# Gate and up products of a chunk, issued in turn into two PSUM banks, in a mixture-of-experts encoder kernel

## The chip, the cores and the metric

The kernel runs on one NeuronCore of a Trainium2 chip. The metric is the device time of one execution in microseconds. Three executions of the kernel before took 4074.81, 4079.47 and 4080.29 us; their median, 4079.47 us, is the time before. One more execution, of 4076.3 us, was recorded by the profiler, and all rows below are of that one.

## The reference, cut to what matters

The program is one encoder layer (projections, dilated attention, a state-space scan, a router, sixteen experts, two layer norms) over 512 and 1024 tokens of width 1024. The change lies in the experts:

```
aff = softmax(h @ w_router);  gate_vals, tok_idx = top_k(aff.T, cap)     # per sequence
xg  = h[tok_idx]                                                         # 16 experts
hid = silu(xg @ w_gate) * (xg @ w_up)                                    # width 2816
out = (hid @ w_down) * gate_vals
y   = zeros_like(h).at[tok_idx].add(out)
```

An expert takes 64 tokens of the short sequence and 128 of the long one, together 192 columns (`CAP` in the code). All weights are float32.

## The kernel before, in words

Seven stages follow one another; the sixth, `stage_experts` (line 1326), is most of the time. It keeps float32 accuracy by splitting each operand x into a rounded part hi and a remainder lo, and by adding three products: hi·hi, hi·lo and lo·hi. The tokens lie in SBUF as 384 columns, 192 of hi beside 192 of lo. `product` (line 1466) therefore issues two matmuls for one 128×128 weight tile: the tile's hi part against all 384 columns, and its lo part against the first 192. Both add into the same PSUM bank.

The 2816 hidden units of an expert are worked off in 22 chunks of 128. For one chunk `gate_up` (line 1470) sums over the 8 tiles of the model width: first all 16 matmuls of the gate projection into one bank (`gu[s][:, 0, :]`), then all 16 of the up projection into the next bank (`gu[s][:, 1, :]`). Chunks alternate between two such pairs of banks (`s` = 0, 1). After the 22 chunks, `down` (line 1478) works off 8 steps of 22 pairs for the output.

The weights come as granules: one granule holds the gate (or the up) weights of a chunk. There are four buffers, two per chunk parity. SyncE waits until a buffer was split (`lo_done`) and then starts the DMA of the granule two chunks later into it (line 1404). ScalarE rounds the granule to `whi` (line 1578) when its DMA has landed, VectorE subtracts to get `wlo` (line 1629) and increments `lo_done`. ScalarE and VectorE each work in an order written out by hand (`part_`, lines 1580 and 1632). After TensorE has ended chunk k (`gran_mm`), ScalarE copies the lo columns out of PSUM, VectorE adds them to the hi columns, ScalarE splits the gate granule of chunk k+2, computes silu, splits the up granule of chunk k+2, and so on; VectorE follows it. So both granules of chunk k+2 are split while TensorE works on chunk k+1.

In the kernel before, TensorE waits for the gate granule of a chunk ahead of the 16 gate matmuls and for the up granule ahead of the 16 up matmuls (line 1473). The first four chunks of an expert also carry the transposes of the next expert's tokens and of the last expert's output rows (lines 1491 to 1516). GpSimd gathers the tokens of coming experts and scatters the rows of the last one with its own DMA queue (lines 1416 to 1434).

The chunk numbers in this text count from 0 to 21 within an expert, and the experts from 0 to 15.

Of the kernel before, what the change touches and what calls it, by code (L numbers as in the profile page):

```python
# [24 lines left out]
KD = D // P  # L25
# [13 lines left out]
CAP = sum(CAPS)  # L39
# [1286 lines left out]
def stage_experts(nc, dram, res):  # L1326
# [11 lines left out]
    GR = 2 * STEPS  # L1338
    PAIRS = FCH // 2
    with ExitStack() as ctx:  # L1340
        m = Mem(nc, ctx, "moe")
        raw = [m.sb(f"raw{c}", [P, HALF, P]) for c in range(4)]
        whi = [m.sb(f"whi{c}", [P, HALF, P], F32R) for c in range(4)]
        wlo = [m.sb(f"wlo{c}", [P, HALF, P], F32R) for c in range(4)]
# [4 lines left out]
        xgT = [m.sb(f"xgT{q}", [P, KD, 2 * CAP], F32R) for q in range(2)]  # L1349
# [7 lines left out]
        gu = [m.ps(f"gu{s}", [P, 2, 512]) for s in range(2)]  # L1357
# [6 lines left out]
        lo_done = m.sem("lo_done")  # L1364
        gran_mm = m.sem("gran_mm")
# [23 lines left out]
        def experts(eng, body):  # L1389

            body(0, 0, True, False)
            with eng.Fori(0, EXPERTS // 2 - 1) as ee:
                for q in range(2):
                    body(2 * ee + 1 + q, 1 - q, False, False)
            body(EXPERTS - 1, 1, False, True)

        @block.sync
        def _(sp):
            sp.dma_start(ident[:], dram["ident"]).then_inc(const_in, 16)
            with sp.Fori(0, EXPERTS) as e:  # L1400
                with sp.Fori(0, PAIRS) as mm:
                    for c in range(4):
                        sp.wait_ge(lo_done, GR * e + 4 * mm + c + 1)
                        sp.dma_start(raw[c][:, 0:KD, :].rearrange("p k n -> p (k n)"),
                                     dram["w_gu"][bass.ds(2 * FCH * e + 4 * mm + c, 1), :, :].rearrange("u p n -> p (u n)")).then_inc(raw_in[c], 16)
                with sp.Fori(0, KD // 2) as mm:
                    for c in range(4):
                        sp.wait_ge(lo_done, GR * e + 2 * FCH + 4 * mm + c + 1)
                        sp.dma_start(raw[c][:].rearrange("p k n -> p (k n)"),
                                     dram["w_dn"][bass.ds(2 * KD * e + 4 * mm + c, 1), :, :].rearrange("u p n -> p (u n)")).then_inc(raw_in[c], 16)  # L1410
# [37 lines left out]
        @block.tensor  # L1448
        def _(pe):
            def fill_tokens(e, b):  # L1450

                for j in range(2):
                    k = 2 * b + j
                    pe.transpose(tr[b % 2][:, CAP * j:CAP * j + NS], xg[0][:, P * k:P * k + P], ident[:])
                    mm = pe.transpose(tr[b % 2][:, CAP * j + NS:CAP * j + CAP], xg[1][:, P * k:P * k + P], ident[0:NP_, 0:NP_])
                mm.then_inc(tok_fill, 1)

            def fill_rows(b):

                pe.sem_inc(held_pe, 1)  # L1460
                lo, hi = (0, NS) if b < 2 else (NS, CAP)
                for j in range(4):
                    mm = pe.transpose(tr[b % 2][0:hi - lo, P * j:P * j + P], oT[:, 4 * (b % 2) + j, lo:hi], ident[:])
                mm.then_inc(row_fill, 1)

            def product(out, c, i, x, start, stop):
                pe.matmul(out[:, 0:2 * CAP], whi[c][:, i, :], x, start=start, stop=False)  # L1467
                return pe.matmul(out[:, 0:CAP], wlo[c][:, i, :], x[:, 0:CAP], start=False, stop=stop)  # L1468

            def gate_up(e, k, s, q):  # L1470
                pe.wait_ge(summed, FCH * e + k + 1)
                for a in range(2):
                    pe.wait_ge(lo_done, 4 + GR * e + 2 * k + a + 1)
                    for i in range(KD):
                        mm = product(gu[s][:, a, :], 2 * s + a, i, xgT[q][:, i, :], i == 0, i == KD - 1)
                    mm.then_inc(gran_mm, 1)

            def down(e, j, s):
                pe.wait_ge(dsummed, KD * e + j + 1)
                for a in range(2):  # L1480
                    pe.wait_ge(hid_lo, FCH * e + HALF * (a + 1))
                    pe.wait_ge(lo_done, 4 + GR * e + 2 * FCH + 2 * j + a + 1)
                    for i in range(HALF):
                        mm = product(dn[s][:], 2 * s + a, i, hid[:, HALF * a + i, :], a == 0 and i == 0, a == 1 and i == HALF - 1)
                    mm.then_inc(gran_mm, 1)

            def body(e, q, first, last):
                pe.wait_ge(tok_done, 4 * e + 4)
                gate_up(e, 0, 0, q)
                if not last:  # L1490
                    pe.wait_ge(xg_in, 32 * e + 64)
                    pe.wait_ge(row_done, 4 * e + 3)
                    fill_tokens(e + 1, 0)
                    pe.wait_ge(row_done, 4 * e + 4)
                    fill_tokens(e + 1, 1)
                gate_up(e, 1, 1, q)
                if not last:
                    pe.wait_ge(tok_done, 4 * e + 5)
                    fill_tokens(e + 1, 2)
                    pe.wait_ge(tok_done, 4 * e + 6)  # L1500
                    fill_tokens(e + 1, 3)
                gate_up(e, 2, 0, q)
                if not first:
                    pe.wait_ge(dsummed, 2 + KD * e)
                    if last:
                        pe.wait_ge(row_done, 4 * e + 4)
                    else:
                        pe.wait_ge(tok_done, 4 * e + 8)
                    fill_rows(0)
                    fill_rows(1)  # L1510
                gate_up(e, 3, 1, q)
                if not first:
                    pe.wait_ge(row_done, 4 * e + 5)
                    fill_rows(2)
                    pe.wait_ge(row_done, 4 * e + 6)
                    fill_rows(3)
                with pe.Fori(2, PAIRS) as mm:
                    for s in range(2):
                        gate_up(e, 2 * mm + s, s, q)
                with pe.Fori(0, KD // 2) as mm:  # L1520
                    for s in range(2):
                        down(e, 2 * mm + s, s)

            pe.wait_ge(const_in, 16)
            pe.wait_ge(xg_in, 32)
            for b in range(4):
                if b >= 2:
                    pe.wait_ge(tok_done, b - 1)
                fill_tokens(0, b)
            experts(pe, body)  # L1530
            pe.wait_ge(dsummed, 2 + KD * EXPERTS)
            for b in range(4):
                pe.wait_ge(row_done, 4 * EXPERTS + 3 + b)
                fill_rows(b)
# [346 lines left out]
```

## Time and profile before

| | |
|---|---|
| median of three executions | 4079.47 us |
| the profiled execution | 4076.3 us, of which the span of the trace is 4074.6 us |
| TensorE matmul, weight load | busy 92% and 80% of the span |
| VectorE, ScalarE, GpSimd | 59%, 44%, 10% |
| granted TensorE clock | 0.954 of full over the span |
| DMA | 684.02 MB, mean 168 GB/s |

A row of a timeline gives the start in us from the span's start, the duration, the engine, the line, the operation, the tiles as out<-in, and the shapes; behind it in brackets the idle time of the engine before it and what ended that. PE is a matmul, PEld the load of its weight tile, which runs beside other matmuls; DVE is VectorE, ACT is ScalarE. Matmuls are pipelined, so their recorded durations overlap, and the distance from start to start is what is read. A busy share of TensorE near 100% therefore says that it had something in hand all the time and not that it could go no faster.

### The profile page before, as it was taken

Reading aid. Unit: us, or ns where it says so; the run is one execution under the profiler, and the core shown is the slowest. Engines: PE = TensorE matmul, PEld = TensorE weight load, DVE = VectorE, ACT = ScalarE, POOL = GpSimd, SP = SyncE. Lnnn points to the kernel's source line nnn. Section 1 sums busy time; section 2 is a strip of 40 time slices with the busy share of each in tenths; the row PEclk is TensorE's granted clock in tenths of the full one; section 3 lists DMA queues with packets and bytes.
Section 4 is the critical chain, followed back from the end, with each engine's and each line's share of the span. In section 5 each row is a group of like instructions: output and inputs, shape, how many; then the busy total and the mean of one; then the engine's idle time right before and its main releaser. Section 6 shows DMA issues by size and latency. Waiting matters only on the chain. (4 is left out here: it accounts for less than half of the span.)

```text
span 4074.6 us, 67375 instructions
## 1 busy us (share of the span) xinstructions
PE 3754.2 (92%) x22676; PEld 3265.2 (80%) x22676; DVE 2404.7 (59%) x3406; ACT 1779.1 (44%) x2808; POOL 417.7 (10%) x365
## 2 busy tenths in 40 slices
PE   8999969989699179999999999999999999999992
PEld 3444458866445169999999999999999999999991
DVE  2300036668734766766766667667667667666665
ACT  1200024531112045655655656556556556556550
POOL 0000012214233000000000000000000000000005
PEclk9999989988699579999999999999999999999996
DMA  5111132101222057777767767767777777676774
GB/s 201 62 49 39 41 78 58 43 20 36 85 84 77 21 182 225 235 223 232 231 219 244 222 214 251 221 216 247 223 226 235 223 231 230 220 241 215 223 243 151
DMA packets 219764, 684.02 MB, mean 168 GB/s; under 512 B 34305, under 2 KB 70817, under 8 KB 218433
## 3 DMA queue, kind: packets, MB, share of 16 engines
q1 hardware_dynamic: 201328, 614.95, 47.4%
q0 software_dynamic: 14576, 53.67, 4.8%
q10 hardware_dynamic: 3808, 14.75, 0.9%
q8 instruction: 28, 0.46, 0.0%
q14 instruction: 24, 0.19, 0.0%
HBM read 636.10 MB, written 47.19 MB: 168 GB/s over the span
## 5 line engine op out<-in xcount | busy, mean ns | idle before, releaser
L1467 PE MATMUL moe_gu<-moe_xgT,moe_whi 128*128 128x384 f32 x5632 | 1627.6, 362 | 2.9 <-DVE moe_wlo L1629 2.9
L1468 PE MATMUL moe_gu<-moe_xgT,moe_wlo 128*128 128x192 f32 x5632 | 1431.0, 254 | 0.0
L1629 DVE TENSOR_TENSOR moe_wlo<-moe_raw,moe_whi 128x1024 fp32r<-128x1024 f32 (+1 forms) x960 | 1262.3, 1329 | 270.2 <-ACT moe_whi L1578 269.6
L1578 ACT CAST moe_whi<-moe_raw 128x1024 fp32r<-128x1024 f32 (+1 forms) x960 | 1071.2, 1133 | 27.1 <-DMA moe_raw<-in_w_gu 27.0
L1468 PEld LDWEIGHTS moe_gu<-moe_xgT,moe_wlo 128*128 128x128 f32 x5632 | 1077.4, 191 | 0.0
L1467 PEld LDWEIGHTS moe_gu<-moe_xgT,moe_whi 128*128 128x128 f32 x5632 | 1058.8, 188 | 5.1 <-issue 3.0
L1467 PE MATMUL moe_dn<-moe_hid,moe_whi 128*128 128x384 f32 x2816 | 812.2, 362 | 15.8 <-DVE moe_wlo L1629 11.9
L1468 PE MATMUL moe_dn<-moe_hid,moe_wlo 128*128 128x192 f32 x2816 | 712.8, 253 | 0.0
L1467 PEld LDWEIGHTS moe_dn<-moe_hid,moe_whi 128*128 128x128 f32 x2816 | 528.5, 188 | 23.2 <-DVE moe_wlo L1629 15.7
L1468 PEld LDWEIGHTS moe_dn<-moe_hid,moe_wlo 128*128 128x128 f32 x2816 | 537.8, 191 | 0.0
L1636 DVE TENSOR_TENSOR moe_guv<-moe_gu,moe_part 128x384 f32<-128x384 f32 x352 | 196.0, 557 | 295.7 <-ACT moe_part L1586 278.5
L177 PE MATMUL prj_ps<-prj_wtm,prj_xt 128*128 128x512 f32 (+1 forms) x960 | 352.0, 525 | 1.0 <-ACT prj_raw L212 1.0
L1586 ACT COPY moe_part<-moe_gu 128x384 f32<-128x384 f32 x352 | 168.1, 478 | 417.5 <-PE moe_gu L1468 414.5
L177 PEld LDWEIGHTS prj_ps<-prj_wtm,prj_xt 128*128 128x128 f32 x960 | 168.3, 190 | 185.5 <-issue 185.5
L1431 POOL DMA_INDIRECT tmp_acc<-moe_og_s,moe_srow_s x16 | 25.8, 1613 | 2290.4 <-ACT moe_og_p L1615 2290.4
L1589 ACT COPY moe_dpart<-moe_dn 128x192 f32<-128x192 f32 x128 | 40.8, 319 | 422.1 <-PE moe_dn L1468 422.1
L1642 DVE TENSOR_TENSOR moe_oT<-moe_dn,moe_dpart 128x192 f32 (+1 forms) x128 | 45.8, 358 | 240.8 <-ACT moe_dpart L1589 239.4
L1600 ACT CAST moe_hid<-moe_prod 128x192 f32 (+1 forms) x352 | 124.2, 353 | 142.0 <-DVE moe_prod L1648 141.4
L149 PE MATMUL prj_ps<-prj_xT,prj_wfm 128*128 128x512 f32 x384 | 167.8, 600 | 11.0 <-DMA prj_xT<-in_xT 11.0
L1088 PE MATMUL mix_po<-mix_wout,mix_mT 128*128 128x512 f32 x384 | 175.0, 616 | 1.3 <-DVE mix_r L1221 1.3
L149 PEld LDWEIGHTS prj_ps<-prj_xT,prj_wfm 128*128 128x128 f32 x384 | 73.9, 193 | 104.0 <-issue 104.0
L440 PE MATMUL att_o<-att_v,att_pT 128*128 128x64 f32 x1280 | 153.5, 271 | 0.0
(216 smaller groups left out, 3181.9 us busy)
## 6 DMA issues: line engine op xcount, KB each, us to landing
moe_raw<-in_w_gu SPq DMA_DIRECT2D x704, 512.0 KB, 4.2
moe_raw<-in_w_dn SPq DMA_DIRECT2D x256, 704.0 KB, 5.7
att_raw<-tmp_qkT SPq DMA_DIRECT2D x32, 384.0 KB, 7.4
prj_wtm<-in_w_in ACTq DMA_DIRECT2D x1, 8192.0 KB, 23.1
prj_xT<-in_xT SPq DMA_DIRECT2D x3, 2048.0 KB, 14.3
tmp_xbc<-prj_xbc POOLq DMA_DIRECT2D x8, 768.0 KB, 3.5
prj_xt<-in_xT SPq DMA_DIRECT2D x12, 512.0 KB, 3.8
tmp_qkT<-prj_qkT POOLq DMA_DIRECT2D x12, 512.0 KB, 3.8
```

What stands on the lines that cost most here:

```text
L149: mm = pe.matmul(ps[:, 3 * s + g, :], wfm[s][:, k, :], xT[:, k, 512 * g:512 * g + 512], start=(k == 0), stop=(k == KD - 1))
L177: mm = pe.matmul(ps[:, n, 0:w], xt[s][:, k, :], wtm[:, k, 512 * n:512 * n + w], start=(k == 0), stop=(k == KD - 1))
L440: mm = pe.matmul(o[j % 2][:, 0:HD], pT[j % 2][:, b // (nb // 2), b % (nb // 2), :], v[s][:, t0 // P + b, :], start=(b == 0), stop=(b == nb ...
L1088: mm = pe.matmul(po[:, 512 * n:512 * n + 512], mT[s][:, k, :], wout[:, k, 512 * n:512 * n + 512], start=(k == 0), stop=(k == KD - 1))
L1467: pe.matmul(out[:, 0:2 * CAP], whi[c][:, i, :], x, start=start, stop=False)
L1468: return pe.matmul(out[:, 0:CAP], wlo[c][:, i, :], x[:, 0:CAP], start=False, stop=stop)
L1578: act.copy(whi[c][:, 0:tiles, :], raw[c][:, 0:tiles, :]).then_inc(hi_done, 1)
L1586: act.copy(part[s][:], gu[s][:, :, CAP:2 * CAP]).then_inc(part_out, 1)
L1600: act.copy(hid[:, bass.ds(k, 1), 0:CAP], prod[s][:].unsqueeze(1)).then_inc(hid_hi, 1)
L1629: dve.tensor_tensor(wlo[c][:, 0:tiles, :], raw[c][:, 0:tiles, :], whi[c][:, 0:tiles, :].bitcast(F32), ALU.subtract).then_inc(lo_done, 1)
L1636: dve.tensor_tensor(guv[s][:], gu[s][:, :, 0:CAP], part[s][:], ALU.add).then_inc(summed, 1)
L1642: dve.tensor_tensor(out, dn[s][:, 0:CAP], dpart[s][:], ALU.add).then_inc(dsummed, 1)
```

## The change

The gate and the up projection of a chunk are no longer issued one after the other. For each of the 8 tiles of the model width, the kernel issues hi of gate, hi of up, lo of gate, lo of up. Consecutive matmuls so write to the two banks in turn. The number of matmuls, their shapes and what each adds to which bank are as before. Ahead of the first of the 32 matmuls there is one wait on `lo_done` in place of two: it is for the count that the up granule reaches, which means both granules. Each bank's last matmul increments `gran_mm`, as before. `down` and all else stay as they are.

```diff
             def gate_up(e, k, s, q):
                 pe.wait_ge(summed, FCH * e + k + 1)
-                for a in range(2):
-                    pe.wait_ge(lo_done, 4 + GR * e + 2 * k + a + 1)
-                    for i in range(KD):
-                        mm = product(gu[s][:, a, :], 2 * s + a, i, xgT[q][:, i, :], i == 0, i == KD - 1)
-                    mm.then_inc(gran_mm, 1)
+                pe.wait_ge(lo_done, 4 + GR * e + 2 * k + 2)
+                for i in range(KD):
+                    x = xgT[q][:, i, :]
+                    for a in range(2):
+                        pe.matmul(gu[s][:, a, 0:2 * CAP], whi[2 * s + a][:, i, :], x, start=(i == 0), stop=False)
+                    for a in range(2):
+                        mm = pe.matmul(gu[s][:, a, 0:CAP], wlo[2 * s + a][:, i, :], x[:, 0:CAP], start=False, stop=(i == KD - 1))
+                        if i == KD - 1:
+                            mm.then_inc(gran_mm, 1)
```

## Rows read from the trace of the kernel before

**Rows 1.** Windows: each engine's busy us (instructions), clock, DMA share, GB/s.

```profile
1461.00:1467.00 6.00, 6.00 (x23) 6.00 (x24) 3.19 (x3) 1.36 (x2) 0.57 (x1) 0.50 0.92 270
1470.00:3990.00 2520.00, 2504.18 (x17329) 2474.03 (x17329) 1693.34 (x2198) 1473.31 (x2259) 110.08 (x118) 1.00 0.72 227
```

**Rows 2.** Waits of TensorE, 1470 to 3990 us: total, times, longest.

```profile
PE moe_dn L1467 <- DVE moe_wlo L1629: 11.9, 16, 0.8
PE moe_dn L1467 <- DVE moe_hid L1654: 3.9, 16, 0.2
```

**Rows 3.** Costliest groups of the page: busy us, mean ns, idle before.

```profile
L1467 PE MATMUL moe_gu<-moe_xgT,moe_whi 128*128 128x384 f32 x5632 | 1627.6, 362 | 2.9 <-DVE moe_wlo L1629 2.9
L1468 PE MATMUL moe_gu<-moe_xgT,moe_wlo 128*128 128x192 f32 x5632 | 1431.0, 254 | 0.0
```

**Rows 4.** Timeline of one chunk and the first matmuls of the next.

```profile
2500.33 0.48 ACT L1586 COPY moe_part<-moe_gu 128x384 f32<-128x384 f32 x1 [1.16 <-PE moe_gu L1468]
...
2503.20 1.22 DVE L1629 TENSOR_TENSOR moe_wlo<-moe_raw,moe_whi 128x1024 fp32r<-128x1024 f32 x1
...
2504.53 0.25 PE L1468 MATMUL moe_gu<-moe_xgT,moe_wlo 128*128 128x192 f32 x1
2504.54 0.19 PEld L1467 LDWEIGHTS moe_gu<-moe_xgT,moe_whi 128*128 128x128 f32 x1
2504.62 0.36 PE L1467 MATMUL moe_gu<-moe_xgT,moe_whi 128*128 128x384 f32 x1
2504.65 0.19 PEld L1468 LDWEIGHTS moe_gu<-moe_xgT,moe_wlo 128*128 128x128 f32 x1
2504.82 0.25 PE L1468 MATMUL moe_gu<-moe_xgT,moe_wlo 128*128 128x192 f32 x1
...
2504.91 0.36 PE L1467 MATMUL moe_gu<-moe_xgT,moe_whi 128*128 128x384 f32 x1
```

**Rows 5.** Timeline where TensorE starts `down` after a wait.

```profile
1567.71 1.62 DVE L1629 TENSOR_TENSOR moe_wlo<-moe_raw,moe_whi 128x1408 fp32r<-128x1408 f32 x1 [0.91 <-ACT moe_whi L1578]
...
1569.38 0.19 PEld L1467 LDWEIGHTS moe_dn<-moe_hid,moe_whi 128*128 128x128 f32 x1 [0.92 <-DVE moe_wlo L1629]
1569.39 0.44 PE L1467 MATMUL moe_dn<-moe_hid,moe_whi 128*128 128x384 f32 x1 [0.69 <-DVE moe_wlo L1629]
1569.49 0.19 PEld L1468 LDWEIGHTS moe_dn<-moe_hid,moe_wlo 128*128 128x128 f32 x1
...
1569.67 0.25 PE L1468 MATMUL moe_dn<-moe_hid,moe_wlo 128*128 128x192 f32 x1
```

**Rows 6.** Timeline of TensorE in the attention stage, scores of one head.

```profile
639.94 0.48 PE L415 MATMUL att_sc<-att_k,att_q 128*128 128x512 f32 x1
640.26 0.40 PE L416 MATMUL att_sc<-att_klo,att_q 128*128 128x512 f32 x1
640.49 0.39 PE L415 MATMUL att_sc<-att_k,att_q 128*128 128x512 f32 x1
640.72 0.39 PE L416 MATMUL att_sc<-att_klo,att_q 128*128 128x512 f32 x1
```

**Rows 7.** ScalarE's waits: the stage, then expert 1's and 15's chunks 4-14.

```profile
ACT moe_whi L1578 <- DMA moe_raw<-in_w_gu: 27.0, 28, 2.4
...
ACT moe_whi L1578 <- DMA moe_raw<-in_w_gu: 3.6, 2, 2.4
...
ACT moe_whi L1578 <- DMA moe_raw<-in_w_gu: 0.3, 1, 0.3
```

**Rows 8.** Timeline of expert 1 around the start of chunk 10.

```profile
1671.77 0.36 PE L1467 MATMUL moe_gu<-moe_xgT,moe_whi 128*128 128x384 f32 x1
...
1672.63 1.23 DVE L1629 TENSOR_TENSOR moe_wlo<-moe_raw,moe_whi 128x1024 fp32r<-128x1024 f32 x1 [2.21 <-ACT moe_whi L1578]
```

**Rows 9.** Timeline of the stage's start: the first splits, the first matmul.

```profile
1459.56 3.50 DVE L1629 TENSOR_TENSOR moe_wlo<-moe_raw,moe_whi 128x1024 fp32r<-128x1024 f32 x3 [0.39 <-ACT moe_whi L1578]
...
1460.93 0.66 PE L1467 MATMUL moe_gu<-moe_xgT,moe_whi 128*128 128x384 f32 x1 [2.87 <-DVE moe_wlo L1629]
```

## The prediction, made before the changed kernel was run

> **What bounds the kernel now.** I read the windows first. Between 1470 and 3990 us, 2520 of the 4074.6 us, TensorE is busy for 2504.18 us at the full clock, while VectorE has 1693 and ScalarE 1473 us of work [rows 1]. The reader is to see that one engine is the bound here, and that nothing done on another one counts unless TensorE comes to wait for it. The waits of TensorE come next: in this stretch it waits 32 times for 15.8 us in all, each time ahead of a `down` step, and never ahead of a gate or up matmul [rows 2]. The groups of the page agree: the 5632 hi matmuls of gate and up show 2.9 us of idle time before them, all of it one wait at the start of the stage, and the 5632 lo matmuls none [rows 3]. So the change can act in two ways only: on the pace at which TensorE passes the matmuls, or by a wait that is not there today.
>
> **The pace of a pair.** The timeline gives the pace: hi starts at 2504.62, lo at 2504.82, the next hi at 2504.91 [rows 4]. A pair takes 0.287 us (eight pairs of a granule, 2.29 us). The next question is what the time consists of. The weight load for a hi tile starts together with the lo matmul before it (2504.54 against 2504.53), and the next weight load starts 0.11 us later, at 2504.65 [rows 4]. After a real stall the same shows without any overlap: hi weights at 1569.38, lo weights 0.11 later, lo matmul at 1569.67, which is 0.29 after the hi weights [rows 5]. I read this as 0.11 us of weight load that the short lo matmul does not cover, and then about 0.18 us of hi matmul, beside which the lo weights load for nothing. Neither term has anything to do with the bank.
>
> **Part 1: the new order.** Nothing is added or removed: 11,264 matmuls in 2816 groups of four. Before, a group is hi, lo, hi, lo: two slots of 0.18 and two of 0.11. Afterwards it is hi, hi, lo, lo. Each weight load still starts when the matmul before it does; beside two hi matmuls it is covered, beside two lo matmuls it is not. That is again 2 × 0.18 + 2 × 0.11 = 0.58 us. No row of before shows a lo after a lo or a hi after a hi in this stage, so this is bounded by the nearest rows: in the attention stage, a matmul that adds into the bank just written follows after 0.23 us (640.49 to 640.72), and one that goes to another bank follows after 0.23 as well (640.26 to 640.49) [rows 6]. By those, alternating gives nothing and costs nothing; the rows resolve 0.01 us, and one ns per group of four is 2.8 us of the whole. As ends I keep a gain of 0.02 us per pair (the lo slot at half of the hi slot, as its columns would have it, 0.09 instead of 0.11) and a loss of 0.002 us per pair, 11 us. I take zero, because the rows with and without a change of bank agree.
>
> **Part 2: one wait for both granules.** This is a wait moved earlier. Behind it stand all 32 matmuls of the chunk, and for their end wait ScalarE's copy and the whole chain of splits. Today the up granule is needed 2.29 us after the chunk's start, afterwards at the start. How late is it ready? In an undisturbed chunk, the chain starts with ScalarE's copy at 2500.33 and VectorE ends the second subtraction at 2503.20 + 1.22 = 2504.42; the chunk that needs it has its first weight load at 2504.54, 0.12 us later [rows 4]. TensorE reacts to such a subtraction in 0.05 us (it ends at 1567.71 + 1.62 = 1569.33, and the weight load starts at 1569.38) [rows 5]. So the new wait is just met, with 0.07 us to spare. That is the cover in nearly all of the 352 chunks. If it were gone, each 0.05 us missing would cost about 10 us, since some 13 chunks of each of 16 experts stand at this distance.
>
> The cover is gone where the weights land late. ScalarE waits 28 times for a weight granule, 27.0 us in all, the longest 2.4 [rows 7]. In each expert from 1 to 15 they fall into the windows of chunks 4 to 14; I suppose that GpSimd's gathers and scatters, which follow the first four chunks, then share the DMA engines. Today such a wait passes unseen, because the up granule has 2.29 us of patience. In expert 1 the second subtraction for chunk 10 ends at 1672.63 + 1.23 = 1673.86, when that chunk has been running since 1671.77 [rows 8]: 2.1 us too late for the new wait, plus the reaction.
>
> The sum. In one expert a first stall shifts TensorE and gives the later granule as much more time, while its landing stays where it is, since its DMA is started by the splits and not by TensorE. So an expert pays for its longest wait, not for the sum. I took the longest wait of each of the experts 1 to 15 from 15 windows (the first, 2.4 us, and the last, 0.3 us, stand in [rows 7]; between them 2.0, 1.8, 0.4, 0.7, 0.8, 1.8, 1.5, 1.5, 1.6, 1.4, 1.3, 0.9 and 0.3). They add up to 18.7 us. Each may first use up the 0.07 us of margin: 18.7 − 15 × 0.07 = 17.6 us. Expert 0 has its own case: the first matmul starts at 1460.93, after one split; the second of three subtractions that together take 3.50 us ends at about 1459.56 + 2.33 = 1461.9 [rows 9]. That is 1.1 us more. Together 18.7 us. Nothing later gives it back: the stalls ahead of `down` hang on the end of chunk 20, which shifts along.
>
> The profiled execution took 4076.3 us, 1.7 more than its span; with 18.7 it becomes 4095. The median of three lies 3.2 us above it, so against the median I forecast 4079.5 + 18.7 = 4098 us. Lower end: the 0.3 to 2.4 us of waiting differ from expert to expert by a factor of eight, so half of it, 9 us, is possible: 4088. Upper end: if the waits of an expert add up after all, 27.0 − 28 × 0.07 + 1.1 = 26 us, and with 2 to 6 us for the pace, 4110.
>
> **Rivals.** *The two banks make TensorE faster.* This is what one would hope for, and it ends on the other side. Its place is the pair's 0.287 us. If the lo slot fell by 0.02 us, a chunk would shrink from 4.59 to 4.27 us. But the chain from a chunk's end to the readiness of the chunk after next is 4.59 − 0.07 = 4.52 us long, so two chunks would take 4.52 + 4.27 = 8.79 instead of 9.18 us: 0.195 per chunk, 69 us over 352, less some 25 for stalls: 4035 us. With all of the pair at the attention stage's 0.23 us for 512 columns (0.26 for 576), it would be 0.275 per chunk and 4008 us. It decides from a gain of 3 ns per pair on, which outweighs the 18.7 us. For it speaks only that no row of this stage shows alternation. Against it speak the equal distances [rows 6] and the 0.11 us of weight load [rows 4, 5]. Chance 12%.
>
> *The stalls stay out.* The weights could land earlier in another execution, or a gain in the pace of a ns or two per pair could pay for the stalls. For it: the longest waits are uneven, and five of them are 0.7 us or less. Against it: they are in 15 of 15 experts. 4080 to 4087 us. Chance 17%.
>
> *The clock falls.* The new stalls are up to 2.3 us long. The first chunk of the stage, after 2.9 us of idle time, ran at a granted clock of 0.50 and passed 23 matmuls in 6 us, 0.52 us per pair instead of 0.29 [rows 1, 9]. If each of 15 stalls cost such a stretch of 12 pairs, that would be 15 × 12 × 0.23 = 42 us on top: 4140 us. Against it: the 16 stalls ahead of `down`, close to 1 us each, left the granted clock at 1.00 over the whole window [rows 1, 2, 5]. Chance 4%.
>
> The Trainium skill has a rule that speaks for a fall of the clock by the change itself: the page "TensorE: Matmul & The Clock Gate", section "A second HAM failure mode: psum-queue depth-cycling", tells of a kernel whose matmuls cycle through PSUM banks, idle for tiny moments between groups, and so swing between the two clock levels. By that rule some of the 1616 us of gate and up work would run at 0.52 instead of 0.29 us per pair, about 130 us for each tenth of it. The attention rows, which change banks at 0.23 us a matmul, bear nothing of it out, and I leave it inside the 4%.
>
> **Chances and range.** The stalls as worked out: 67%. Within them, 4088 to 4110 us. The measurement of this kernel tells apart about 0.2%, 8 us. Slower by more than that: 0.67 less a twentieth that falls short, plus the clock's 0.04, some 0.68; within it 0.17 plus that rest, 0.20; faster 0.12. For eight in ten the range takes in the case without stalls and some of the worse ones: 4074 to 4124 us.
>
> **What would show it.** Right: TensorE's waits list gate and up matmuls waiting for `wlo`, some 15 to 30 times, 15 to 27 us in all, in chunks 8 to 11; four matmuls from hi of gate to the next hi of gate take 0.57 to 0.58 us; the granted clock stays at 1.00. Wrong: a group of four that takes 0.56 us or less, or waits on all chunks, which would mean that the 0.07 us were not there.

## The result, and the profile after

The changed kernel took 4089.19 us (median of 20 runs, 4080.31 to 4095.48), the kernel before, run in turn with it, 4074.89 us (20 runs). The ratio is 1.0037 with a 95% interval of 1.0030 to 1.0043: slower by about 15 us (14.3 by the medians). The profiled execution took 4088.7 us with a span of 4087.0, 12.4 us more than the span before.

The windows of the changed kernel, with the columns of [rows 1]:

```profile
1470.00:4000.00 2530.00, 2502.77 (x17314) 2469.55 (x17314) 1694.41 (x2199) 1474.79 (x2260) 108.49 (x118) 1.00 0.71 226
```

TensorE is still the bound and the clock is still 1.00, but in 10 us more it is busy for no longer than in [rows 1]. Its waits, from 1430 us on, say why:

```profile
PE moe_gu L1476 <- DVE moe_wlo L1633: 15.0, 23, 4.0
...
PE moe_dn L1467 <- DVE moe_wlo L1633: 12.2, 16, 0.8
PE moe_dn L1467 <- DVE moe_hid L1658: 3.8, 16, 0.2
```

The two groups of `down` are those of [rows 2]. The first line is new: gate and up matmuls wait for the subtraction 23 times. Only one such wait was there before, 2.9 us at the start of the stage [rows 3]; it is the one of 4.0 now. The groups of the page, with the columns of [rows 3]:

```profile
L1476 PE MATMUL moe_gu<-moe_xgT,moe_whi 128*128 128x384 f32 x5632 | 1506.8, 348 | 15.2 <-DVE moe_wlo L1633 15.0
...
L1478 PE MATMUL moe_gu<-moe_xgT,moe_wlo 128*128 128x192 f32 x5632 | 1028.1, 264 | 0.0
```

Their busy sums fell (1028 us for the lo matmuls instead of 1431), yet that is no gain: recorded durations overlap, and which overlap is counted depends on the order.

One of the new stalls is seen in expert 1, at the start of chunk 10, where [rows 8] stood before:

```profile
1671.41 1.05 ACT L1582 CAST moe_whi<-moe_raw 128x1024 fp32r<-128x1024 f32 x1 [1.02 <-DMA moe_raw<-in_w_gu]
...
1672.49 1.23 DVE L1633 TENSOR_TENSOR moe_wlo<-moe_raw,moe_whi 128x1024 fp32r<-128x1024 f32 x1 [0.84 <-ACT moe_whi L1582]
...
1672.78 0.36 PE L1478 MATMUL moe_gu<-moe_xgT,moe_wlo 128*128 128x192 f32 x2
...
1673.77 0.30 PEld L1476 LDWEIGHTS moe_gu<-moe_xgT,moe_whi 128*128 128x128 f32 x2 [0.81 <-DVE moe_wlo L1633]
1673.77 0.62 PE L1476 MATMUL moe_gu<-moe_xgT,moe_whi 128*128 128x384 f32 x2 [0.64 <-DVE moe_wlo L1633]
...
1674.23 0.36 PE L1478 MATMUL moe_gu<-moe_xgT,moe_wlo 128*128 128x192 f32 x2
```

The chain is complete in these lines: the weights land late (ScalarE idle 1.02 us), the second subtraction ends at 1672.49 + 1.23 = 1673.72, and the first weight load follows 0.05 us later. The row counts 0.64 us of idle time. The stall costs some 0.24 us more than it says: an undisturbed hi starts 0.16 us before the record of the lo ahead of it ends, and the two hi matmuls after it take 0.46 us to the next lo, where an undisturbed pair takes 0.38, since the first weight load is uncovered.

Elsewhere the new order runs a little faster than the old. Four matmuls of an undisturbed chunk:

```profile
2331.91 0.54 PE L1476 MATMUL moe_gu<-moe_xgT,moe_whi 128*128 128x384 f32 x2
2332.12 0.36 PEld L1478 LDWEIGHTS moe_gu<-moe_xgT,moe_wlo 128*128 128x128 f32 x2
2332.29 0.36 PE L1478 MATMUL moe_gu<-moe_xgT,moe_wlo 128*128 128x192 f32 x2
2332.40 0.30 PEld L1476 LDWEIGHTS moe_gu<-moe_xgT,moe_whi 128*128 128x128 f32 x2
2332.49 0.53 PE L1476 MATMUL moe_gu<-moe_xgT,moe_whi 128*128 128x384 f32 x2
```

Such a group is too short to measure the pace at a hundredth of a us. ScalarE's copy at the end of each chunk serves as a ruler: from the end of chunk 12 to the end of chunk 20 of expert 5 there are eight chunk lengths without a stall. Before, then after:

```profile
2319.08 0.48 ACT L1586 COPY moe_part<-moe_gu 128x384 f32<-128x384 f32 x1 [1.16 <-PE moe_gu L1468]
...
2355.76 0.48 ACT L1586 COPY moe_part<-moe_gu 128x384 f32<-128x384 f32 x1 [1.14 <-PE moe_gu L1468]
```

```profile
2325.35 0.48 ACT L1590 COPY moe_part<-moe_gu 128x384 f32<-128x384 f32 x1 [1.13 <-PE moe_gu L1478]
...
2361.89 0.48 ACT L1590 COPY moe_part<-moe_gu 128x384 f32<-128x384 f32 x1 [1.12 <-PE moe_gu L1478]
```

Eight chunks take 36.68 us before and 36.54 after, so a chunk is 0.0175 us shorter (2 ns per group of four), 6 us over 352. The account of the profiled executions: waits 15.0 − 2.9 = 12.1, plus 22 × 0.24 = 5.3, less 6: 11.4 us, of the 12.4 that the spans differ by. The stalls can also be read from the copies alone: the time from the copy of chunk 4 to that of chunk 13 of an expert, less nine undisturbed chunks and less what the same reading gives before, comes to 17.6 us over experts 1 to 15. With the 1.1 us of the start and less 6 for the pace that is 12.7 us, for the 12.4.

### The profile page after: what moved, and what is told of

Its sections match the earlier page's. It is cut to its first block and busy times, and to the rows that moved or that the text cites. A ratio compares the mean times of both kernels' runs of the same rounds, so it can differ in the third digit from the quotient of the medians.

```text
span 4087.0 us, 67031 instructions
## 1 busy us (share of the span) xinstructions
PE 3753.5 (92%) x22676; PEld 3262.6 (80%) x22676; DVE 2405.2 (59%) x3406; ACT 1779.4 (44%) x2808; POOL 417.8 (10%) x365
## 5 line engine op out<-in xcount | busy, mean ns | idle before, releaser
L1476 PE MATMUL moe_gu<-moe_xgT,moe_whi 128*128 128x384 f32 x5632 | 1506.8, 348 | 15.2 <-DVE moe_wlo L1633 15.0
L1582 ACT CAST moe_whi<-moe_raw 128x1024 fp32r<-128x1024 f32 (+1 forms) x960 | 1071.8, 1134 | 18.8 <-DMA moe_raw<-in_w_gu 18.5
L1478 PE MATMUL moe_gu<-moe_xgT,moe_wlo 128*128 128x192 f32 x5632 | 1028.1, 264 | 0.0
L1478 PEld LDWEIGHTS moe_gu<-moe_xgT,moe_wlo 128*128 128x128 f32 x5632 | 1015.9, 188 | 0.0
L1476 PEld LDWEIGHTS moe_gu<-moe_xgT,moe_whi 128*128 128x128 f32 x5632 | 854.4, 192 | 21.6 <-DVE moe_wlo L1633 15.3
```

Source lines behind the costliest of these rows:

```text
L1476: pe.matmul(gu[s][:, a, 0:2 * CAP], whi[2 * s + a][:, i, :], x, start=(i == 0), stop=False)
L1478: mm = pe.matmul(gu[s][:, a, 0:CAP], wlo[2 * s + a][:, i, :], x[:, 0:CAP], start=False, stop=(i == KD - 1))
L1582: act.copy(whi[c][:, 0:tiles, :], raw[c][:, 0:tiles, :]).then_inc(hi_done, 1)
```

## Experiments

Each time stands beside that of the kernel before, run in turn with it. Four kernels were run once only, and this is said there: executions of one and the same kernel before lie up to 12 us apart (4068.18 to 4080.29), so what such a kernel shows is read from its waits and its ruler.

**The wait alone.** Order of before, one wait for both granules.

```diff
-                for a in range(2):
-                    pe.wait_ge(lo_done, 4 + GR * e + 2 * k + a + 1)
+                pe.wait_ge(lo_done, 4 + GR * e + 2 * k + 2)
+                for a in range(2):
                     for i in range(KD):
```

> The order of the matmuls of before (all of gate, then all of up), but with the single wait for both granules ahead of the 32 matmuls. Theory: the wait is the whole loss, and the new order of the matmuls gives back a little (four matmuls took 0.5712 us after, 0.5733 before, 2816 times 2.1 ns = 6 us). Then this kernel has the loss without the gain: gate matmuls wait for the subtraction some 20 to 25 times in chunks 8 to 11, four matmuls take 0.573 us, and it runs about 5 us above the changed kernel, near 4094 us where before stands at 4075. Rival, the order of the matmuls is what costs and the wait is covered: no waits, the time of before.

4091.55 us beside 4074.76, ratio 1.0046 (1.0032 to 1.0060), which is 18.7 us (16.8 by the medians). TensorE's wait of gate and up in this kernel:

```profile
PE moe_gu L1467 <- DVE moe_wlo L1629: 15.6, 24, 4.0
```

The loss comes with the wait and without the new order. Against the changed kernel the intervals overlap (1.0030 to 1.0043), so the times do not show that this kernel is the slower of the two; its pace is the unchanged one, the ruler reads 36.67 us (2322.34 to 2359.01).

**The order alone, in one bank.** Two tiles of a granule at a time: hi, hi, lo, lo; two waits as before.

```diff
                     pe.wait_ge(lo_done, 4 + GR * e + 2 * k + a + 1)
-                    for i in range(KD):
-                        mm = product(gu[s][:, a, :], 2 * s + a, i, ...)
+                    for i0 in range(0, KD, 2):
+                        for i in range(i0, i0 + 2):
+                            pe.matmul(gu[s][:, a, 0:2 * CAP], whi[2 * s + a][:, i, :], ...)
+                        for i in range(i0, i0 + 2):
+                            mm = pe.matmul(gu[s][:, a, 0:CAP], wlo[2 * s + a][:, i, :], ...)
```

> Gate and up one after the other with their two waits as before, but two weight tiles of the same granule are taken together: hi, hi, lo, lo, all four into the same bank. Theory that the pace hangs on the order of long and short matmuls (what a weight load lies beside) and not on the bank: four matmuls take 0.571 us as in the changed kernel, no wait of gate or up, about 4069 us, 6 below before. Rival, that the pace of the changed kernel comes from the change of bank: 0.573 us and the time of before, 4075.

4067.14 us beside 4074.76, ratio 0.9984 (0.9975 to 0.9993): faster than both kernels. There is no gate or up wait but the first; ScalarE still waits 31 times for weights, and TensorE does not come to feel it:

```profile
PE moe_gu L1476 <- DVE moe_wlo L1632: 2.9, 1, 2.9
```

```profile
ACT moe_whi L1581 <- DMA moe_raw<-in_w_gu: 25.2, 31, 1.8
```

The ruler in this kernel:

```profile
2312.98 0.48 ACT L1589 COPY moe_part<-moe_gu 128x384 f32<-128x384 f32 x1 [1.14 <-PE moe_gu L1478]
...
2349.51 0.48 ACT L1589 COPY moe_part<-moe_gu 128x384 f32<-128x384 f32 x1 [1.12 <-PE moe_gu L1478]
```

36.53 us, the pace of the changed kernel, with all four matmuls going into one bank. So the pace that it gained is none of the banks' doing.

**The banks in turn, without the order.** hi of gate, lo of up, hi of up, lo of gate, so that each lo goes to another bank than the hi before it; the first of the 8 tiles keeps the order of the changed kernel.

```diff
-                    for a in range(2):
-                        pe.matmul(gu[s][:, a, 0:2 * CAP], ...)
-                    for a in range(2):
-                        mm = pe.matmul(gu[s][:, a, 0:CAP], ...)
...
+                    turn = [("hi", 0), ("hi", 1), ("lo", 0), ("lo", 1)] if i == 0 else [("hi", 0), ("lo", 1), ("hi", 1), ("lo", 0)]
+                    for n, (part, a) in enumerate(turn):
+                        w, c = (whi, 2 * CAP) if part == "hi" else (wlo, CAP)
+                        mm = pe.matmul(gu[s][:, a, 0:c], w[2 * s + a][:, i, :], x[:, 0:c], ...)
```

> Both projections together with the single wait as in the changed kernel, but in the order hi of gate, lo of up, hi of up, lo of gate: long and short matmuls in turn as before, and every lo goes to another bank than the hi before it (the first of the 8 tiles keeps the order of the changed kernel). Theory that the order of long and short sets the pace: 0.573 us for four, stalls as in the changed kernel, about 4094 us. Rival, the change of bank sets it: 0.571 us or less, 4089 us or less.

4093.95 us, ratio 1.0049 (1.0036 to 1.0063). The ruler reads 36.74 us (2329.40 to 2366.14): the pace is that of before or a hair slower. So the change of bank is neither needed for the gain nor enough for it.

**The scatter taken out of the changed kernel** (run once). The experts' rows are left out of the result.

```diff
-                    pool.indirect_dma_start(dram["acc"], ..., og[i][:], None, compute_op=ALU.add).then_inc(scat_out, 16)
+                    pool.dma_start(dram["acc"][P * i:P * i + 1, 0:512], og[i][0:1, 0:512]).then_inc(scat_out, 16)
```

> The changed kernel, with each indirect scatter of an expert's rows replaced by a plain DMA of 2 KB from the same queue, so that the experts' rows are left out of the result. Theory that the scatters make the weights of chunks 8 to 11 late: almost no wait of gate or up after the first, those waits fall from 15 us to about 4 (the first one alone), and the time falls to about 4071 us. Rival, that the gathers or the weights' own rate make them late: the waits stay near 15 us.

4069.78 us beside 4073.09. TensorE's and ScalarE's waits in this kernel:

```profile
PE moe_gu L1475 <- DVE moe_wlo L1632: 5.6, 6, 4.0
```

```profile
ACT moe_whi L1581 <- DMA moe_raw<-in_w_gu: 4.1, 9, 0.6
```

ScalarE waits 4.1 us for weights, against 18.5 in the changed kernel with its scatters and 27.0 in [rows 7]; 1.6 of the 5.6 us of TensorE's waits are left beside the first. (By the copies the stalls of experts 1 to 15 come to 4.5 us, for 17.6.) No granule of chunk 8 or 10 is late any more; what is left is all at chunk 9.

This does not clear the gathers, for the edit moved them too: GpSimd starts a gather when the scatter before it has landed. In expert 1, the scatter and the gather of the changed kernel, then the gather of this one:

```profile
1649.64 1.65 POOL L1431 DMA_INDIRECT tmp_acc<-moe_og_s,moe_srow_s  x1 [166.98 <-ACT moe_og_p L1619]
...
1662.84 1.74 POOL L1422 DMA_INDIRECT moe_xg_s<-tmp_h,moe_grow_s  x1 [0.86 <-POOL moe_grow_p L1418]
```

```profile
1655.10 1.01 POOL L1422 DMA_INDIRECT moe_xg_s<-tmp_h,moe_grow_s  x1 [0.83 <-POOL moe_grow_p L1418]
```

The gather comes 7.7 us earlier. What parts the two is that experts 14 and 15 have a scatter and no gather, since there are no tokens left to fetch. In the traces of all twelve kernels ScalarE never waits in these two experts for a gate or up granule later than those of chunk 8, though it waits up to 1.2 us for these; in experts 1 to 13 it waits for chunk 10 as well, in 12 of the 13 both before and in the changed kernel. (Without the scatters the late granules of chunk 9 are in experts 1 to 13 alone, too.) So the lateness of chunk 8 goes with the scatter and that of chunk 10 with the gather behind it. Of the 27.0 us of [rows 7], 17.1 are at chunk 10.

**The old order for the late chunks only.** The changed kernel, with chunks 8 to 11 of every expert and chunk 0 of the first as before, for which the loop is written as three.

```diff
-                gate_up(e, 0, 0, q)
+                (gate_up_old if first else gate_up)(e, 0, 0, q)
...
-                with pe.Fori(2, PAIRS) as mm:
-                    for s in range(2):
-                        gate_up(e, 2 * mm + s, s, q)
+                for lo, hi, form in ((2, 4, gate_up), (4, 6, gate_up_old), (6, PAIRS, gate_up)):
+                    with pe.Fori(lo, hi) as mm:
+                        for s in range(2):
+                            form(e, 2 * mm + s, s, q)
```

> The changed kernel, but chunks 8 to 11 of every expert and chunk 0 of the first expert keep the order and the two waits of before. Theory that the loss lies only in the stalls of these chunks: no gate or up wait of more than a few tenths of a us, the gain of pace stays for 18 of 22 chunks (about 5 us), about 4070 us. Rival, that the single wait costs a little in all chunks (the margin of 0.07 us is not there): still above before, 4080 us or more.

4099.35 us, ratio 1.0065 (1.0051 to 1.0079). This missed: slower than the changed kernel. TensorE's waits between 1470 and 4000 us:

```profile
PE moe_gu L1484 <- issue: 10.4, 5, 2.3
PE moe_gu L1486 <- issue: 5.2, 5, 1.6
...
PE moe_gu L1484 <- DVE moe_wlo L1642: 3.3, 1, 3.3
```

The stalls at chunks 8 and 10 are gone, as meant. In their place TensorE idles ten times for no releaser ("issue"). The queue that fetches instructions grew, first of the kernel before, then of this one:

```profile
q8 instruction: 28, 0.46, 0.0%
```

```profile
q8 instruction: 92, 1.51, 0.1%
```

The last line of the waits, 3.3 us, is put down to a subtraction, but it is a gap of the same kind. It stands at 2895.96 us at the start of expert 9, as the ten others stand at the starts of experts 3, 5, 7, 11 and 13, and both granules of that chunk had been split by 2890.15.

**The three loops alone.** The kernel before, with nothing changed but the loop in three parts.

```diff
-                with pe.Fori(2, PAIRS) as mm:
+                for lo, hi in ((2, 4), (4, 6), (6, PAIRS)):
+                    with pe.Fori(lo, hi) as mm:
...
```

> The kernel before, order and waits untouched, but TensorE's loop over chunks 4 to 21 is written as three loops (4 to 7, 8 to 11, 12 to 21), as in the kernel that kept the old order in chunks 8 to 11. That kernel had no stalls in chunks 8 to 11, yet it was slower: TensorE stood idle 10 times, 15.6 us in all, for no wait that the profile shows, near the starts of experts, and the queue that brings instructions made 92 transfers in place of 28. Theory: the longer program is what costs. Then this kernel has the same 92 transfers and idle times, and loses 20 to 30 us against before, some 4100 us. Rival, that the mixture of orders cost: 28 transfers, the time of before.

4116.13 us, ratio 1.0100 (1.0084 to 1.0115): 42 us, more than expected. It makes 92 instruction transfers too, and idles 12 times:

```profile
PE moe_gu L1467 <- issue: 21.8, 12, 2.4
```

```profile
1942.00:1948.80 6.80, 5.53 (x21) 5.20 (x20) 0.51 (x1) 0.00 (x0) 0.00 (x0) 0.50 0.52 157
```

The twelve gaps stand in pairs at the starts of experts 3, 5, 7, 9, 11 and 13. Ahead of each an instruction transfer begins, 0.6 to 1.1 us before the gap (at 1938.11 us for the gap of 2.08 us that ends at 1940.83, at 1941.19 for that of 1.27 us that ends at 1943.60), while the kernel before has no instruction transfer at all between 1896 and 3852 us. The second fence is a window that begins 1.2 us behind the first of these two gaps and holds the second: the clock stood at 0.50, and it had fallen by 1942 us, before the second gap began. There are six stretches like it, 3 to 7 us long, in which TensorE is busy for 30 us in all. At half the pace that is an estimate of 15 us lost; with the 21.8 us of gaps it accounts for 37 of the 42. So the miss of the kernel with mixed orders is the longer program and not the mixture.

**The width of the lo matmul** (two kernels, each run once; order and waits of before).

```diff
-                        mm = product(gu[s][:, a, :], 2 * s + a, i, ...)
+                        x = xgT[q][:, i, :]
+                        pe.matmul(gu[s][:, a, 0:2 * CAP], whi[2 * s + a][:, i, :], x, ...)
+                        mm = pe.matmul(gu[s][:, a, 0:256], wlo[2 * s + a][:, i, :], x[:, 0:256], ...)
```

The other kernel has `CAPS[1]`, which is 128, in place of 256.

> Order and waits of before; the lo matmul of gate and up takes 128 columns in place of 192, which leaves out the lo part of the weights for the 64 tokens of the short sequence. Theory of the prediction, that the slot of a lo matmul is the 0.11 us of the next weight load: the pace does not change, 4.587 us from chunk to chunk, the time of before. Rival, that a lo matmul costs by its columns: 64 columns less are some 0.027 us per pair, 16 pairs 0.43 us per chunk, of which the chain of splits lets through about half, some 85 us less in all.

> Order and waits of before; the lo matmul of gate and up takes 256 columns in place of 192, which adds the product lo times lo for 64 columns. Theory of the weight load: 64 more columns first fill what the load leaves open, so a lo slot grows by about 0.005 to 0.010 us only, 0.08 to 0.16 us per chunk, 30 to 55 us in all. Rival, cost by columns: 0.027 us per pair, 0.43 us per chunk, 150 us.

128 columns: 4077.09 us beside 4073.09. 256 columns: 4141.07. The rulers, 128 and then 256 columns:

```profile
2322.49 0.48 ACT L1588 COPY moe_part<-moe_gu 128x384 f32<-128x384 f32 x1 [1.16 <-PE moe_gu L1477]
...
2359.16 0.48 ACT L1588 COPY moe_part<-moe_gu 128x384 f32<-128x384 f32 x1 [1.14 <-PE moe_gu L1477]
```

```profile
2341.07 0.48 ACT L1588 COPY moe_part<-moe_gu 128x384 f32<-128x384 f32 x1 [1.37 <-PE moe_gu L1477]
...
2379.45 0.48 ACT L1588 COPY moe_part<-moe_gu 128x384 f32<-128x384 f32 x1 [1.35 <-PE moe_gu L1477]
```

36.67 us: a third of the lo columns taken away changes nothing. 38.38 us: a third added costs 0.21 us per chunk, 13 ns per lo matmul, half of the rival's 27 and somewhat more than the 5 to 10 expected. The rows with 128 columns show what stays:

```profile
2503.53 0.22 PE L1477 MATMUL moe_gu<-moe_xgT,moe_wlo 128*128 128x128 f32 x1
2503.53 0.19 PEld L1476 LDWEIGHTS moe_gu<-moe_xgT,moe_whi 128*128 128x128 f32 x1
2503.59 0.39 PE L1476 MATMUL moe_gu<-moe_xgT,moe_whi 128*128 128x384 f32 x1
2503.64 0.19 PEld L1477 LDWEIGHTS moe_gu<-moe_xgT,moe_wlo 128*128 128x128 f32 x1
...
2503.82 0.22 PE L1477 MATMUL moe_gu<-moe_xgT,moe_wlo 128*128 128x128 f32 x1
```

The hi matmul now follows the lo after 0.06 us instead of 0.09, but the next weight load still comes 0.11 us after the one before, and the pair still takes 0.29. So at 128 and 192 columns the lo slot is set by something other than the columns. The weight load beside it fits; but every matmul here has a load of its own, so no run parts the load from another cost that is the same for each matmul.

**Eight at a time, and pairs in both projections.** Eight hi, then eight lo, of one granule (run once); and the pairs of the second experiment in `down` too.

```diff
                     for i in range(KD):
-                        mm = product(gu[s][:, a, :], 2 * s + a, i, ...)
+                        pe.matmul(gu[s][:, a, 0:2 * CAP], whi[2 * s + a][:, i, :], ...)
+                    for i in range(KD):
+                        mm = pe.matmul(gu[s][:, a, 0:CAP], wlo[2 * s + a][:, i, :], ...)
```

The fence is the edit of the first of the two; the second has the edit shown under the order alone, and the like in `down`.

> As the kernel with two tiles at a time in one bank, but all eight tiles of a granule: eight hi, then eight lo, same bank, waits of before. Theory that the gain sits at the places where long follows long and short follows short (4 + 4 of them per granule there, 7 + 7 here): 4.565 us per chunk becomes about 4.55, some 4 us less than with pairs. Rival, that what counts is only that hi and lo do not take strict turns: 4.565 us.

> The kernel with two tiles at a time in one bank and the two waits of before (it took 4067 us beside 4075), with the same order hi, hi, lo, lo in the output projection too, where 5 pairs and a single tile make up a granule. Theory: each group of four gains 2.1 ns there as well, 256 granules times 5 groups, 2.7 us; about 4064 us. Rival: the odd tile or the other shapes lose it again, as the eights did: 4067 to 4070.

Both theories missed. With eights, 4086.91 us beside 4073.09, and the ruler reads 36.89 us (2324.65 to 2361.54): a loss of 0.026 us per chunk where pairs gain 0.019. With pairs in `down` as well, 4068.97 us, ratio 0.9988 (0.9979 to 0.9997), not told apart from pairs in gate and up alone, as the rival had it. In `down` itself the pairs gave nothing: a step, from one of ScalarE's copies to the next, takes 6.31 us before (2380.80 to 2387.11) and 6.31 us here (2377.33 to 2383.64). So the gain cannot come simply from long following long and short following short. Why pairs gain 2 ns per group of four in gate and up is not settled by these runs.

## Why the prediction was right

*The wait for both granules*: the term was 18.7 us. The kernel with the wait alone lost 18.7 by its ratio, 13 to 24 by its interval and 16.8 by its medians, so the term is confirmed, and the agreement to a tenth is chance. Its parts hold as well. By the copies, the stalls of experts 1 to 15 come to 17.6 us in the changed kernel, 18.0 with the wait alone and 16.0 in the kernel with the banks in turn. The prediction had 17.6 for the longest wait of each expert, and the sum of all waits would have been 25. How an expert comes to pay for less than the sum is seen in ScalarE's waits for weights, of the changed kernel:

```profile
ACT moe_whi L1582 <- DMA moe_raw<-in_w_gu: 18.5, 27, 1.3
```

In [rows 7] it was 27.0 us in 28 waits, the longest 2.4: what TensorE loses at chunk 8, ScalarE no longer waits for at chunk 10. The waits at chunk 8 are 9.8 us before and 8.8 after, those at chunk 10 fall from 17.1 to 9.6. For a single expert the list was no guide, as the weights land differently in each execution: expert 4 lost 1.1 us where its longest wait had been 0.4, expert 1 lost 1.5 where it had been 2.4. That the sum came out so exactly is luck in part.

A margin was there: in the changed kernel's trace 27 chunk starts follow within 0.06 us on the end of their second subtraction, all of them chunks 8 and 10 of experts 1 to 15. (22 of the 27 are long enough for the list of waits.) Apart from the very first start, the first weight load of all others comes 0.09 us or more behind it. An undisturbed one:

```profile
2337.36 1.22 DVE L1633 TENSOR_TENSOR moe_wlo<-moe_raw,moe_whi 128x1024 fp32r<-128x1024 f32 x1
...
2338.68 0.30 PEld L1476 LDWEIGHTS moe_gu<-moe_xgT,moe_whi 128*128 128x128 f32 x2
```

That is 0.10 us, where [rows 4] have 0.12: the chunk became 0.02 us shorter and the chain of splits did not, so of the 0.07 us of margin some 0.05 were left. The start of expert 0 cost 1.1 us, 4.0 for 2.9, as worked out. The supposition that gathers and scatters make the weights late held for both, the scatter for chunk 8 and the gather for chunk 10; that they do it by sharing the DMA engines is not shown.

*The pace*: this was the mis-sized term. I took zero, the runs gave 6 us back, 1 ns per pair, inside the ends that I had kept (20 ns gain, 2 ns loss). The reading behind it was right in what it excluded, the banks, and in a lo slot of 0.11 us that is not its columns', which the narrow lo matmul confirmed; that it is the weight load is likely and not shown. It was too coarse in adding fixed slots: three orders of the same matmuls measured 36.53, 36.68 and 36.89 us, and fixed slots would make them equal. With the wait at 18.7 and the pace at −6, the sum is 12.7, near the 15 measured; the forecast of 4098 us also stood on a median of three runs 4.6 us above that of the twenty.

*The rivals*: the banks gave nothing, by the two kernels that part order and bank. The clock stayed at 1.00 from 1470 to 4000 us, with a change of bank at every matmul of gate and up and with stalls whose rows show 1.0 us at most behind the first. That idle time of TensorE can be followed by a fall of the clock is shown by the kernel with three loops, where a gap of 2.08 us was followed, just over 1 us after its end, by 0.50. Three slips in the working changed nothing: four and not five of the fifteen longest waits are 0.7 us or less; the stalls ahead of `down` are 0.8 us at most [rows 2], not close to 1; and 0.26 us for a pair makes some 0.25 us per chunk and 4016 us in place of 4008.

## What to carry to other kernels

When a wait is moved earlier, set the end of what it waits for against the new place in the trace, chunk by chunk, not in the mean: some 13 of 22 chunks passed with 0.05 us to spare, and two, whose weights a scatter and a gather make late, paid for nearly everything. A buffer's patience (here 2.29 us between gate and up) can be hiding lateness that no list of the bounding engine's waits shows; look for it in the waits of the engines that feed it. And separate the order of instructions from the place they write to: the little that the change gained could be had with neither its banks nor its wait, 0.16% below the kernel before.

## What the runs showed of the hardware beyond that

A loop cut into three, with the same work, took the instruction transfers from 28 to 92 and cost 42 us. Instructions were then brought in anew all through the stage, where the kernel before has no such transfer between 1896 and 3852 us; this was seen as idle time of TensorE with the releaser "issue", at twelve places, each of them just behind the start of such a transfer. That TensorE waited for the transfer is read from this order in time; no run shows it otherwise. The chip paid the same for a lo matmul of 128 and of 192 columns (36.67 and 36.68 us per eight chunks), and 13 ns more for 256. The same order of matmuls that saved 2 ns per four in gate and up saved nothing in `down` (6.31 us per step).
